# First units of a Strassen-Winograd FFN product in another order, an earlier first copy, and state copies at another place

### What does this kernel compute?

```python
def swiglu(h, w_in, w_out):
    gt, up = jnp.split(h @ w_in, 2, axis=-1)
    return (jax.nn.silu(gt) * up) @ w_out          # h: (tokens, 1024), hidden 2816

def decoder_layer(x, c, conv_prev, pool_prev, ...):
    ...
    x = layer_norm(DN_ALPHA * x + FFN_RES * gt1 * swiglu(h, ffn1_w_in, ffn1_w_out), ...)
    h = x * (1 + sc2) + sh2
    m, new_conv, new_pool = hybrid_mixer(h, conv_prev, pool_prev, ...)
    x = layer_norm(DN_ALPHA * x + gt2 * m, ln2_g, ln2_b)
    h = x * (1 + sc3) + sh3                         # second FFN: where the change acts
    x = layer_norm(DN_ALPHA * x + FFN_RES * gt3 * swiglu(h, ffn2_w_in, ffn2_w_out), ln3_g, ln3_b)
    return x, new_conv, new_pool
# the new states: the old rows but the first (29 of 30, 14 of 15 per decode token), and one new row
```

### Which lines change?

Three parts. On TensorE, units 0 and 1 of both groups get an order of their own, in which p1 of unit 1, p5 of unit 0 and p6 of unit 1 stand ahead of the first background step. On ScalarE the wait for the last row sum moves from before the first copy to before the third kind of copy (s167 of unit 0), unit 1's s1 is copied right behind unit 0's, and unit 0's s16 goes into two unused chunks of the other group's h tile instead of scr0. The two state copies go from SyncE's queue late in f2a to GpSimd's queue behind the sixth weight load of the first group's output product.

```diff
-            def __init__(self, g, hh, tbuf, xb, yb, cb):
+            def __init__(self, g, hh, tbuf, other, xb, yb, cb):
...
+                self.first = other[:, 6:8, :].rearrange("p c n -> p (c n)").bitcast(F32)
...
             def snap(self, name, u):
-                return snap[name][u % 2][:, 0:self.H]
+                return (self.first if name == "s16" and u == 0 else snap[name][u % 2])[:, 0:self.H]
...
-        QA = Quad(GA, h_t["a"], xs_bf, ([0, 1], [2, 3]), [6, 7], [4, 5])
-        QB = Quad(GB, h_t["b"], VS, ([0], [1]), [2], [3])
+        QA = Quad(GA, h_t["a"], xs_bf, h_t["b"], ([0, 1], [2, 3]), [6, 7], [4, 5])
+        QB = Quad(GB, h_t["b"], VS, h_t["a"], ([0], [1]), [2], [3])
...
# tensor_program, winograd
-                for u in range(FC + 1):
+                p1(0)
+                p1(1)
+                p5(0)
+                p6(0)
+                p2(0)
+                p7(0)
+                p6(1)
+                hook(0)
+                p4(0)
+                p3(0)
+                p2(1)
+                p7(1)
+                for u in range(2, FC + 1):
                     if u < FC:
                         p1(u)
                     if u > 0:
...
# scalar_program
-            def winograd(q, st, behind, hook):
-                for sig, key in behind:
-                    sig.wait_ge(e, key)
-
+            def winograd(q, st, ln, hook):
...
                 for u in range(FC + 1):
-                    if u < FC:
+                    if u < FC and u != 1:
                         take_snap("s1", 1, "m1", u)
+                    if u == 0:
+                        take_snap("s1", 1, "m1", 1)
                     if u > 0:
                         hook(u - 1)
                     if u < FC:
                         take_snap("s16", 6, "hid", u)
                     if u > 0:
                         silu("s16", "c12", "z12", u - 1)
+                    if u == 0:
+                        V.wait_ge(e, ("sum", ln))
                     if u < FC:
                         take_snap("s167", 7, "hid", u)
                         silu("s1", "c11", "z11", u)
...
-            winograd(QA, "f2a", [(V, ("sum", "2b"))], lambda u: bg.step(1) if paced("f2a", u) else None)
+            winograd(QA, "f2a", "2b", lambda u: bg.step(1) if paced("f2a", u) else None)
...
-            winograd(QB, "f2b", [(V, ("sum", "3a"))], lambda u: bg.step(1) if paced("f2b", u) else None)
+            winograd(QB, "f2b", "3a", lambda u: bg.step(1) if paced("f2b", u) else None)
...
# gpsimd_program
             for oc in range(KC):
                 load_out(oc)
+                if oc == 5:
+                    e.dma_start(out=ncs_d[:, :, :], in_=sconv[:, 1:30, :]).then_inc(*DM("sshift").mark(0, step=16))
+                    e.dma_start(out=nps_d[:, :, :], in_=spool[:, 1:15, :]).then_inc(*DM("sshift").mark(1, step=16))
...
# sync_program, during f2a
             for j in range(FC):
                 bg.step(1)
-                if j == 16:
-                    e.dma_start(out=ncs_d[:, :, :], in_=sconv[:, 1:30, :]).then_inc(*DM("sshift").mark(0, step=16))
-                    e.dma_start(out=nps_d[:, :, :], in_=spool[:, 1:15, :]).then_inc(*DM("sshift").mark(1, step=16))
```

### What does the profiler show before the change?

How to read it: one execution, slowest core, us unless ns; L and a number is a source line. 1 busy time by engine, 2 the same in 40 slices (tenths; PEclk the granted TensorE clock), 3 DMA queues, 4 the chain that set the end, 5 groups by cost and what they waited for, 6 DMA issues and landing times.

```text
span 1552.0 us, 25190 instructions; the slowest of 8 cores (1536.9 to 1552.0 us)
## 1 busy us (share of the span) xinstructions
PE 1454.4 (94%) x9341; PEld 865.2 (56%) x9410; DVE 847.2 (55%) x1223; ACT 558.1 (36%) x875; POOL 133.3 (9%) x249
## 2 busy tenths in 40 slices
PE   2999999999999999999999999997999898999995
PEld 1666666444444567766654564444788664444454
DVE  0243324465213466873377676258888335799466
ACT  1221112243112274561137456113555211555324
POOL 2001111110110000000000000000000010001000
PEclk9999999999999999999999999999999999999998
DMA  9989989979757777554567866666465956467722
GB/s 200 161 167 189 202 178 190 183 137 214 145 94 165 145 197 207 154 106 100 97 148 179 227 152 141 129 106 139 82 123 106 179 119 121 69 127 147 162 70 96
DMA packets 94984, 227.08 MB, mean 146 GB/s; under 512 B 10848, under 2 KB 36192, under 8 KB 94688
## 3 DMA queue, kind: packets, MB, share of 16 engines
q0 software_dynamic: 37072, 124.11, 49.5%
q1 hardware_dynamic: 57216, 99.22, 20.5%
q10 hardware_dynamic: 576, 2.14, 0.4%
HBM read 299.64 MB, written 40.11 MB: 219 GB/s over the span
## 4 chain that ended last, share of the span: by engine, by line
PE 81%; DMA 7%; issue 4%; DVE 4%; ACT 3%; SPq 1%; POOL 0%; DVEq 0%; ACTq 0%; POOLq 0%
PE ps L389 55%; PE ps L486 17%; PE ps L723 4%; DMA ring<-ffn_w_in 4%; PE ps L602 3%; DMA VS<-R 2%; DVE VB L1112 1%; DVE VB L1109 1%; PE ps L407 1%; SPq L1916 1%; DMA XS<-tp_dr 1%; DVE hB L1109 1%; ACT L792 1%; ACT rstd_sb L792 1%; DMA cwv<-tp_dr 1%
## 5 line engine op out<-in xcount | busy, mean ns | idle before, releaser
L389 PE MATMUL ps<-R,ring 128*128 128x348 bf16 (+1 forms) x2229 | 382.4, 331 | 10.9 <-DMA ring<-ffn_w_in 8.6
L389 PEld LDWEIGHTS ps<-R,ring 128*128 128x128 bf16 x2240 | 218.4, 98 | 168.9 <-issue 11.8
L389 PE MATMUL ps<-hB,ring 128*128 128x512 bf16 x1311 | 294.9, 382 | 10.8 <-ACT scr L792 4.2
L792 ACT ACTIVATE scr<-ps 128x1024 f32<-128x1024 f32 (+3 forms) x176 | 142.5, 810 | 382.2 <-PE ps L389 323.2
L389 PE MATMUL ps<-hA,ring 128*128 128x348 bf16 x1824 | 276.1, 310 | 4.0 <-ACT scr L792 2.1
L389 PEld LDWEIGHTS ps<-hA,ring 128*128 128x128 bf16 x1824 | 176.1, 97 | 98.4 <-issue 5.8
L389 PEld LDWEIGHTS ps<-hB,ring 128*128 128x128 bf16 x1344 | 131.4, 98 | 167.6 <-issue 16.0
L1109 DVE TENSOR_TENSOR R<-ps,scr 128x1024 bf16<-128x1024 f32 (+2 forms) x64 | 69.5, 1096 | 200.5 <-PE ps L389 162.0
L792 ACT ACTIVATE scr<-VB 128x1044 f32<-128x1044 f32 (+3 forms) x56 | 51.5, 919 | 307.5 <-DVE VB L1112 115.2
L1112 DVE SCALAR_TENSOR_TENSOR VB<-ps,modT,XS 128x1044 f32<-128x1044 f32 (+4 forms) x48 | 44.6, 931 | 88.0 <-PE ps L389 59.8
L1717 POOL DMA_DIRECT2D ring<-ffn_w_in x88 | 46.9, 538 | 436.4 <-PE ps L389 203.8
(11 more groups left out here) (211 smaller groups left out, 1694.8 us busy)
## 6 DMA issues: line engine op xcount, KB each, us to landing
ring<-ffn_w_in POOLq DMA_DIRECT2D x88, 512.0 KB, 8.6
ring<-w_in POOLq DMA_DIRECT2D x40, 512.0 KB, 8.6
ring<-ffn_w_out POOLq DMA_DIRECT2D x48, 352.0 KB, 8.1
ring<-w_ada POOLq DMA_DIRECT2D x28, 512.0 KB, 11.0
XS<-tp_dr SPq DMA_DIRECT2D x48, 288.0 KB, 4.2
tp_dr<-VS SPq DMA_DIRECT2D x32, 288.0 KB, 9.3
XS<-x_b SPq DMA_DIRECT2D x16, 512.0 KB, 9.4
VS<-R SPq DMA_DIRECT2D x128, 64.0 KB, 6.7
```

Of the source, the lines that this page charges most:

```text
L389: ins = e.matmul(o, lt, rt[:, c0:c0 + n], start=(k == 0), stop=(k == nk - 1))
L792: e.activation(out=out, in_=in_, func=func, bias=bias, scale=scale).then_inc(*A.mark(*keys))
```

### What were the times without the change?

| | |
|---|---|
| time, median of 3 runs (lowest to highest) | 1549.72 us (1548.62 to 1552.2) |
| the profiled execution's own time | 1553.5 us |
| its span on the slowest core (all cores: 1536.9 to 1552.0) | 1552.0 us |
| TensorE busy | 1454.4 us, 94% |
| VectorE, ScalarE, GpSimd busy | 55%, 36%, 9% |
| granted TensorE clock, mean by core | 0.984 to 0.987 |
| chain of waits, TensorE's share | 81% |

### Did it help?

Run time went down by 0.58%.

| | before | after |
|---|---|---|
| median, each of 8 runs | 1549.13 us | 1541.01 us |
| ratio, after to before | | 0.9942, 95% interval 0.9929 to 0.9955 |
| profiled execution: own time | 1553.5 us | 1541.87 us |
| profiled execution: span of the slowest core (all cores) | 1552.0 (1536.9 to 1552.0) | 1540.3 (1527.1 to 1540.3) |

The kernel became faster by 0.58%, about 9 us (7 to 11 by the interval). The medians are of all executions, and the ratio leaves out executions that were disturbed from outside on one die; this is why the two differ a little.

The account below looks back on a forecast made before the run. TensorE was taken as the second FFN's bound except at each group's start, where it waits for ScalarE's first copy, with VectorE bounding next; 1549.7 - 4.3 - 4.7 - 2 = 1538.7, say 1538.5 us, range 1533.5 to 1543.5.

Parts of the forecast that it names:

- The mechanism: Start of each token group in the second FFN: ScalarE's copies follow the square directly, so TensorE's products start earlier.
- The first start, 4.3 us forecast: First token group of the second FFN: unit 2's first product near 1080.0 instead of 1084.30 us, about 4.3 us gained.
- the limit behind the last sum: Start of the first group: VectorE bounds next, eight operations of 0.69 us plus about three ScalarE steps, about 7.3 us.
- The second start, 4.7 us forecast: Second token group of the second FFN: same shape as the first, about 4.7 us gained.
- a shorter slow stretch: Second group's start: part of the 4.7 us was to come from a shorter slow-clock stretch; no separate size given.
- The later wait for the reciprocal root: Later in each group's start: this wait was to move along unchanged; no gain counted.
- The state copies, 2 us forecast: One core's TensorE paused 4.16 us beside these copies; 2 us of it counted as gain, as other cores showed none.
- The way to the slow side: Copies holding the weight loads' queue about 50 us: seventh output block some 15 us late, near 1555 us; slower 0.05.

### Why was the prediction right, and which terms were off?

The prediction was 1538.5 us (1533.5 to 1543.5), as 4.3 us at the start of the second FFN's first token group, 4.7 us at the start of the second and 2 us from the state copies. Measured were 1541.01 us and a ratio of 0.9942 (0.9929 to 0.9955), about 9 us of the 11 forecast. The time came out near the forecast with the first start smaller, the second larger and the copies' part not settled.

The main cause is the shorter stop of TensorE at the two starts. Before, it waited there 7.7 and 6.5 us for ScalarE's first copy, which stood behind the preceding row sums on VectorE; after, the copy follows ScalarE's last square and no longer the sums, and the remaining stops are 2.4 and 2.2 us in the first group and 1.0 and 1.9 us in the second. Counted by stages, the median core's first input product fell from 155.8 to 152.7 us and the second from 148.9 to 143.7 us: 8.3 us of the 9. With the state copies put back in their old place, the rest of the change still gave 0.9947.

**The mechanism: right.** The forecast said that ScalarE's copy, freed from its wait for the sums, lets TensorE go on earlier. With the late wait but the old order of units the kernel took 0.995 of before and the two input products 152.7 and 146.3 us; with the new order but the old wait it took 0.9972, and they took 152.8 and 149.5 us (the state copies were at their new place in both). In the first group the wait without the order gives the whole gain of 3.1 us; the order without the wait gives as much in the median, but nothing in three of the eight cores (155.4 to 155.6 us). In the second the wait gives 2.6 us alone, the order nothing alone, and both together 5.2.

**The first start, 4.3 us forecast: 3.1 us.** The mis-sized term is the limit behind the last sum. The forecast took a chain of VectorE and ScalarE, 7.3 us from the last sum to unit 2's first product (a unit is 128 hidden channels, done in seven half-size products; unit 2 is the third). It was 9.05 us on the slowest core. The chain itself was on time: its last step, VectorE's first multiply for unit 0, ended at 1081.71 us, 6.6 us after the sum. What the forecast left out is on TensorE. The new order puts the first statistics of the layer norm ahead of the next products, and they use two PSUM banks that VectorE's addition c11 of unit 0 still holds; TensorE stood 2.15 us for that, with four products still to do before unit 2's first. And behind the stop its clock was at the lower level:

```profile
1060.00:1078.50 18.50, 13.25 (x87) 7.92 (x85) 18.29 (x22) 5.39 (x8) 1.06 (x2) 1.00 0.58 135
1078.50:1083.30 4.80, 4.77 (x27) 3.40 (x28) 2.49 (x4) 2.38 (x5) 0.53 (x1) 0.64 0.26 24
1083.30:1092.80 9.50, 6.83 (x60) 5.53 (x57) 6.85 (x11) 7.23 (x11) 0.53 (x1) 1.00 0.59 100
1092.80:1097.00 4.20, 4.15 (x23) 3.05 (x24) 0.86 (x2) 3.56 (x5) 0.00 (x0) 0.59 0.00 0
```

These are stretches of the kernel after on that core: length, busy time of TensorE, weight loads, VectorE, ScalarE and GpSimd, then the granted clock, the DMA share and GB/s. The mean of 0.64 mixes the two levels of 1.2 and 2.4 GHz; the four products that take 0.89 us each from start to start at the higher level, 3.6 us together, took 5.2 us. The clock is the larger part of what was missing. With the state copies put back and all else changed, core 2 had the same stop of 2.15 us and a granted clock of 1.00 through it and behind it:

```profile
1072.90 0.38 PE L419 MATMUL ps<-hB,ones_bf 128*128 128x512 bf16 x1 [2.15 <-DVE poolw L1123]
...
1077.40 1.05 PE L487 MATMUL ps<-hA,ring 128*128 128x260 bf16 x8
```

There unit 2's first product (the second row) came 7.9 us after the last sum, which ended at 1069.51, and the whole input product, with no slow product behind the later stop either, took 150.0 us. It was 7.9 us as well in the three cores of the changed kernel whose slow products came earlier, while VectorE still summed; their input product took 151.4 to 151.6 us, 4.2 to 4.4 us under before, which is the gain forecast. So of the 1.75 us by which 9.05 exceeds 7.3, about 0.6 us are the stop with the four products behind it, and 1.15 us the clock. A kernel with other banks for the statistics was not tried.

**The second start, 4.7 us forecast: 5.2 us.** Here the statistics did not wait for a bank, and unit 2's first product came 6.5 us after the last sum, less than the 7.3 reckoned. The forecast counted part of the gain as a shorter slow stretch, and on the slowest core all of it went: before, the granted clock was 0.53 in the 5 us behind the stop; after, it was 1.00:

```profile
1314.00:1319.00 5.00, 5.00 (x14) 1.73 (x13) 2.07 (x4) 0.60 (x1) 0.00 (x0) 0.53 0.01 1
```

```profile
1298.40:1304.00 5.60, 4.62 (x22) 1.79 (x20) 5.17 (x7) 2.64 (x4) 1.07 (x2) 1.00 0.66 105
1304.00:1309.00 5.00, 3.14 (x16) 1.36 (x16) 4.71 (x7) 1.28 (x3) 0.53 (x1) 1.00 0.52 100
```

The first line is of before, the other two of after. In core 3 slow products (up to 1.91 us) appeared behind the later wait for the reciprocal root instead, and its input product took 145.4 us.

**The later wait for the reciprocal root, said to move along unchanged: right in its length.** It is 2.7 us in each group in both kernels; the pace of the products behind it is another matter, as core 3 shows.

**The state copies, 2 us forecast: not settled more closely than 0 to 5 us.** Moved alone they gave 0.998 (0.9965 to 0.9994), about 3 us; with all of the change but their move the kernel took 0.9947 against 0.9942, which is no difference within the intervals. A way in which they can act was seen: with them at the old place, one core in eight stopped in the middle of a product, for 4.2 us in the kernel before and 2.9 us in the changed kernel with the copies put back; in four profiled kernels with them at the new place, 32 cores, none did. In the profiled execution of before it was the core that ended last, at 1552.0 against 1547.0 us for the next; with the copies put back it was not (1536.0 against 1536.8 us), and there the stop did not set the time. Each is one execution, so how often it strikes is open.

**The way to the slow side, copies that hold the weight loads' queue: its condition did not arise.** The forecast gave it some 15 us of delay if the copies held the queue for about 50 us. One pair of copies landed after 18.2 and 22.4 us on the slowest core, and TensorE did not wait for weights in the output product. With three pairs, weight loads landed after 56.8 us on one core (median of five), TensorE stood 22 to 26 us in every core, in seven of the eight for weights, and the ratio was 1.0104: true in kind, and a longer stop than the forecast had for that case.

### What carries over to other kernels?

A wait at the head of a stage in an engine's program holds up everything behind it: place it ahead of the first instruction that truly needs it, and give an early copy a buffer of its own if a shared one is the only reason for the wait (here both were done together, and the buffer was not tried apart). When products are moved ahead of a wait, look at what the next instruction in the new order needs, bank by bank; here statistics that had cost no time became a stop of their own. A stop that is made shorter but not short enough can keep its slow-clock stretch or pass it on to the next stop, as the one cut from 6.5 to 4.7 us by the new order without the late wait did, so judge such a change by the whole stage and on every core: the median over cores can hide two kinds.

### What did the runs show of the hardware that was not expected?

TensorE stopped in the middle of a product, without a semaphore in the program at that point, and at the same matmul for 4.16 us in two executions with state copies beside it: in the kernel before, and with three times the copies. A third core, with three times the copies, stopped 2.76 us at that matmul, and core 5 of the changed kernel with the copies put back 2.93 us. Around each of these four stops one of the two queues that carry instructions (q8) moved a packet: in three of them within the stop, in the core with 2.76 us right at its start. For the kernel before, core 2, from 1213 to 1216 us, this is its row (packets, MB, share):

```profile
q8 instruction: 1, 0.02, 3.1%
```

In cores 1 and 6 of the same execution, which did not stop, that packet came between 1200 and 1203 us, and in core 4 between 1203 and 1206. So a likely cause is that the next block of instructions came late beside the copies; this was not isolated, and the trace does not say which engine a packet is for. The Trainium skill, "Runtime: NRT & Kernel Launch", section "Instruction fetch mechanics", says that each sequencer fetches its instructions through a DMA queue of its own in 16 KiB blocks and that this is mostly hidden. The block size agrees with that queue in the trace (77 packets, 1.26 MB, 16.4 KB each); if the late block is the cause, it was not hidden beside the state copies.

The same wait for the reciprocal root, 2.7 us in the second group and with the same work before and behind it, had a different price from kernel to kernel, and from core to core within one. The products behind it took 1.02 to 1.03 us, the higher level, in all eight cores of the kernel before, whose first stop of the group was 6.53 us with slow products behind it. They took up to 1.91 us in all eight cores with the new order but the old wait (first stop 4.70 us, slow products behind it), and in seven of eight with the late wait but the old order (stops of 2.8 and 1.5 us, no slow products). With the whole change (stops of 0.98 and 1.86 us, no slow products) it was one core of eight, and with the whole change but the state copies put back, with the same two stops, four of eight. The runs show no simple rule in this, only that a stop can cost clock at the next one in one core and not in another with the same stops.
